# Scaling and splitting of token blocks interleaved with the modulation units

## The diff under test

Tables: the columns of `small` are put in another order. The first 210 columns (105 KB) are loaded at the start; the other 705.5 KB come in a second transfer, behind that of unit f 0. Token tiles are loaded by turns with the first three modulation units.

Order: on PE, ACT and DVE the squares, transposes, unit splits, products, joins and finishes of the modulation, and the scaling and splitting of the token blocks, are written in one interleaved order: blocks 0 and 1 after the first pair of units, and so on. The first gate product (f 0) is cut by blocks, and its first block is put before the last join.

Engines: VectorE makes the upper and the lower half of every block in `hT`; GpSimd no longer subtracts here, and copies the own tokens' two halves from `hT` to `hown`.

The diff, cut to its core:

```diff
@@ -49,12 +49,13 @@
 
 SMALL = {}
 _at = 0
-for _n, _w in (("cc", 2 * KB), ("bm", 3 * KB), ("ng", KB), ("lb", 4 * HEADS), ("gH", 1), ("gA", 1), ("gq", 1),
-               ("gk", DH), ("ident", P), ("sel", TOK), ("cosl", 4 * DH), ("sinl", 4 * DH),
-               ("coso", TOK), ("sino", TOK), ("parts", 2), ("pairs", P), ("rot", P), ("mf", NEAR), ("mb", NEAR)):
+for _n, _w in (("cc", 2 * KB), ("bm", 3 * KB), ("ng", KB), ("lb", 4 * HEADS), ("parts", 2), ("ident", P),
+               ("gH", 1), ("gA", 1), ("gq", 1), ("gk", DH), ("sel", TOK), ("cosl", 4 * DH), ("sinl", 4 * DH),
+               ("coso", TOK), ("sino", TOK), ("pairs", P), ("rot", P), ("mf", NEAR), ("mb", NEAR)):
     SMALL[_n] = slice(_at, _at + _w)
     _at += _w
 SMALL_COLS = _at
+SMALL_FIRST = SMALL["gH"].start
 
 
 
...
@@ -353,7 +355,7 @@
 
         def h_wait(eng, k):
 
-            eng.wait_ge(h_odd if k % 2 else h_even, k // 2 + 1)
+            eng.wait_ge(h_lo, k + 1)
 
         def raw_wait(eng, n):
 
...
@@ -391,13 +393,16 @@
 
         @block.sync
         def _(sp):
-            sp.dma_start(small[:], a["small"]).then_inc(small_in, 16)
-
-            for i in range(TILES // 2):
+            sp.dma_start(small[:, 0:SMALL_FIRST], a["small"][:, 0:SMALL_FIRST]).then_inc(small_in, 16)
+
+            def tokens_load(i):
                 sp.dma_start(xt[:, 2 * i:2 * i + 2, :],
                              a["tokens"][2 * i * P:(2 * i + 2) * P, :].rearrange("(t p) d -> p t d", p=P)
                              ).then_inc(x_in[i], 16)
+
             for n in range(len(UNITS)):
+                if n < TILES // 2:
+                    tokens_load(n)
                 before = BEFORE[n]
                 if before is not None:
 
...
@@ -412,6 +417,7 @@
                     sp.wait_ge(sum_ready, KB if RAW[n] == RING else 2 * KB)
                 sp.dma_start(raw_unit(n).rearrange("p k c -> p (k c)"), unit_source(n)).then_inc(raw_in[RAW[n]], 16)
                 if UNITS[n] == ("f", 0):
+                    sp.dma_start(small[:, SMALL_FIRST:], a["small"][:, SMALL_FIRST:]).then_inc(tables_in, 16)
                     sp.dma_start(masks[:], a["masks"]).then_inc(masks_in, 16)
                     sp.dma_start(lamq[:], a["lam"].rearrange("p (i d) -> p i d", d=DH)).then_inc(lam_in, 16)
...
@@ -438,6 +444,8 @@
 
                 o = OWN.index((what, u))
                 m = split_index(what, u)
+                if (what, u) == ("hq", 0):
+                    pe.wait_ge(own_ready, 1)
                 lo_wait(pe, m)
                 if o >= 2:
                     pe.wait_ge(prod_copied, o - 1)
...
@@ -531,22 +541,29 @@
                                   split_buffer(m)[:, :, k, cb * P:(cb + 1) * P], start=(k == 0), stop=(k == KB - 1))
                 last.then_inc(prod_ready, 1)
 
+            def gate_f_block(h, k):
+
+                def toks(part):
+                    return hT[:, k, part, :].rearrange("p (a b) -> p a b", b=TC)[:, 0::2, :]
+                w = split_buffer(split_index("f", h))
+                last = mm3(ps[0].rearrange("p (a b) -> p a b", b=TC), w[:, 0, k, 0:P], w[:, 1, k, 0:P],
+                           toks(0), toks(1), k == 0, k == KB - 1)
+                if k == KB - 1:
+                    last.then_inc(f_ready, 1)
+
+            def first_gate(k):
+
+                if k == 0:
+                    lo_wait(pe, split_index("f", 0))
+                h_wait(pe, k)
+                gate_f_block(0, k)
+
             def gate_f_logits(h):
 
-                m = split_index("f", h)
-                lo_wait(pe, m)
-                if h > 0:
-                    pe.wait_ge(f_copied, h)
-
-                def toks(k, part):
-                    return hT[:, k, part, :].rearrange("p (a b) -> p a b", b=TC)[:, 0::2, :]
-                w = split_buffer(m)
+                lo_wait(pe, split_index("f", h))
+                pe.wait_ge(f_copied, h)
                 for k in range(KB):
-                    if h == 0:
-                        h_wait(pe, k)
-                    last = mm3(ps[0].rearrange("p (a b) -> p a b", b=TC), w[:, 0, k, 0:P], w[:, 1, k, 0:P],
-                               toks(k, 0), toks(k, 1), k == 0, k == KB - 1)
-                last.then_inc(f_ready, 1)
+                    gate_f_block(h, k)
 
             def gate_b_logits(h):
 
...
@@ -589,17 +606,32 @@
                               start=True, stop=True)
                 last.then_inc(xT_ready, 1)
 
-            for t in range(4):
-                x_transposes(t)
+            x_transposes(0)
+            x_transposes(1)
             pe.wait_ge(sc_ready, 1)
-            for o, (_, u) in enumerate(MOD):
-                mod_product(u)
-                if o == 0:
-                    x_transposes(4)
-                    x_transposes(5)
-                if o > 0:
-                    mod_join(MOD[o - 1][1])
-            mod_join(MOD[-1][1])
+            mod_product(MOD[0][1])
+            x_transposes(2)
+            mod_join(MOD[0][1])
+            x_transposes(3)
+            mod_product(MOD[1][1])
+            x_transposes(4)
+            mod_join(MOD[1][1])
+            x_transposes(5)
+            mod_product(MOD[2][1])
+            mod_product(MOD[3][1])
+            mod_join(MOD[2][1])
+            mod_join(MOD[3][1])
+            mod_product(MOD[4][1])
+            mod_product(MOD[5][1])
+            mod_join(MOD[4][1])
+            mod_product(MOD[6][1])
+            mod_join(MOD[5][1])
+            mod_product(MOD[7][1])
+            mod_join(MOD[6][1])
+            first_gate(0)
+            mod_join(MOD[7][1])
+            for k in range(1, KB):
+                first_gate(k)
 
             def key_block(i):
 
...
@@ -825,11 +858,12 @@
 
             act.wait_ge(small_in, 16)
             f(modT[:, 0:KB, :], cc, ACT.Sigmoid).then_inc(sig_c, 1)
-            for t in range(TILES):
-                act.wait_ge(x_in[t // 2], 16)
-                link(f(sqx[:], xt[:, t, :], ACT.Square, accum_out=ssx[:, t:t + 1]))
-                if t % 2:
-                    act.sem_inc(ssx_ready, 1)
+
+            def squares(i):
+                act.wait_ge(x_in[i], 16)
+                for t in (2 * i, 2 * i + 1):
+                    link(f(sqx[:], xt[:, t, :], ACT.Square, accum_out=ssx[:, t:t + 1]))
+                act.sem_inc(ssx_ready, 1)
 
             def xT_copy(t):
                 act.wait_ge(xT_ready, t + 1)
...
@@ -847,25 +881,41 @@
                 f(htmp[:, k % 4, TL:T], src[:, TL:T], ACT.Identity, scale=modT[:, KB + k, 1:2],
                   bias=modT[:, k, 1:2]).then_inc(h_ready, 1)
 
-            n_mod = len(MOD)
-            for m in range(n_mod):
-                split_hi(m)
-                if m == 3:
-                    xT_copy(4)
-                    xT_copy(5)
-                if m >= 2:
-                    prod_copy(*MOD[m - 2])
+            def mod_hi(o):
+                split_hi(split_index(*MOD[o]))
+
+            squares(0)
+            mod_hi(0)
+            squares(1)
+            mod_hi(1)
+            prod_copy(*MOD[0])
+            squares(2)
+            mod_hi(2)
+            prod_copy(*MOD[1])
+            mod_hi(3)
+            xT_copy(4)
+            xT_copy(5)
             modulate(0)
+            mod_hi(4)
+            prod_copy(*MOD[2])
+            prod_copy(*MOD[3])
+            mod_hi(5)
             modulate(1)
-            prod_copy(*MOD[-2])
+            prod_copy(*MOD[4])
             modulate(2)
-            prod_copy(*MOD[-1])
+            mod_hi(6)
             modulate(3)
-            split_hi(n_mod)
-            for k in range(4, KB):
-                modulate(k)
-            for m in range(n_mod + 1, n_mod + SLOTS):
-                split_hi(m)
+            prod_copy(*MOD[5])
+            mod_hi(7)
+            prod_copy(*MOD[6])
+            split_hi(split_index("f", 0))
+            modulate(4)
+            modulate(5)
+            prod_copy(*MOD[7])
+            modulate(6)
+            modulate(7)
+            split_hi(split_index("hq", 0))
+            split_hi(split_index("hq", 1))
 
             act.wait_ge(lb_ready, 1)
             f(om[:], lbd[:], ACT.Sigmoid).then_inc(om_ready, 1)
...
@@ -1121,17 +1171,12 @@
                 v.tensor_tensor(modT[:, sc, :], modT[:, sc, :], bc(c["ng"][:, sh].unsqueeze(2), [P, 2, 2]),
                                 ALU.mult).then_inc(mod_final, 1)
 
-            def h_upper(k):
+            def h_parts(k):
                 dve.wait_ge(h_ready, k + 1)
-                v.tensor_copy(hown[:, k, 0, :], htmp[:, k % 4, 0:TOK])
                 v.tensor_copy(hT[:, k, 0, :], htmp[:, k % 4, :]).then_inc(h_hi, 1)
-
-            def h_lower_odd(k):
-                if k % 2:
-                    dve.wait_ge(h_hi, k + 1)
-                    v.tensor_tensor(hown[:, k, 1, :], htmp[:, k % 4, 0:TOK], hown[:, k, 0, :].bitcast(F32), ALU.subtract)
-                    v.tensor_tensor(hT[:, k, 1, :], htmp[:, k % 4, :], hT[:, k, 0, :].bitcast(F32),
```

(81 more changed lines are left out.)

## The program it belongs to

```python
mod = jax.nn.silu(c) @ w_mod[l] + b_mod[l]
shift, scale, gate = jnp.split(mod[:, None, :], 3, axis=-1)
mod_c = jax.nn.silu(c_ctx) @ w_mod[l] + b_mod[l]
shift_c, scale_c, gate_c = jnp.split(mod_c, 3, axis=-1)
h = _rms(x, norm_gain[l]) * (1.0 + scale) + shift
hc = _rms(ctx, norm_gain[l]) * (1.0 + scale_c) + shift_c
...
k_l = _apply_rope(_qk_heads(h @ _cols(W, "attn_k"), k_norm_gain[l]), cos, sin)
f_l = _log_forget(h @ _cols(W, "hgrn_f_fwd"), lb_f)
q_h = jax.nn.silu(h @ _cols(W, "hgrn_q")).reshape(B, T, H_HEADS, H_DK)
...
return (g_a * (ya @ w_ba) + g_h * (yh @ w_bh)) @ w_o
```

## Baseline

| what | value |
|---|---|
| time, median of 3 (lowest, highest) | 523.77 us (522.48, 524.12) |
| profiled execution: its time; span of the slowest core shown | 521.75 us; 520.2 us |
| busy over the span: PE, DVE, ACT, POOL | 475.5 (91%), 335.1 (64%), 240.7 (46%), 93.6 us (18%) |
| PE busy in 50 to 55, 55 to 60, 60 to 65 us | 2.41, 0.00, 4.51 us |
| granted clock of PE in the same stretches | 1.00, 0.60, 0.50 |
| DMA engines' busy share in 35 to 40, 50 to 55, 55 to 60 us | 0.95, 0.30, 0.00 |
| GB/s moved in 35 to 40 us | 320 |
| transfer of the tables `small` | 810.5 KB, 6.7 us from issue to landing |

### Its profile

The page is one execution under the profiler, slowest core; times in us unless marked ns, Lnnn a source line. Parts: engine busy times, 40 slices in busy tenths (PEclk is TensorE's granted clock), DMA queues, the critical chain, the costliest instruction groups (busy, mean ns, idle before and its releaser), DMA issues.

```text
span 520.2 us, 8818 instructions; the slowest of 8 cores (515.4 to 520.2 us)
## 1 busy us (share of the span) xinstructions
PE 475.5 (91%) x3224; PEld 427.6 (82%) x3224; DVE 335.1 (64%) x488; ACT 240.7 (46%) x334; POOL 93.6 (18%) x84
## 2 busy tenths in 40 slices
PE   0798389899999999999999999998999999989787
PEld 0775369798998888989989999996888988779777
DVE  1497995877668799688295757476563212486763
ACT  2687816832543544444263635264323102657561
POOL 0201410000000010000569761433000000024230
PEclk9999699999999999999999999999999999989798
DMA  7989146634344433546203131300314042867750
GB/s 223 335 300 312 44 130 258 220 123 161 122 179 148 161 122 122 201 163 222 103 25 140 43 121 55 108 1 1 110 54 163 21 162 82 261 224 228 254 167 20
DMA packets 12601, 76.60 MB, mean 147 GB/s; under 512 B 1360, under 2 KB 1808, under 8 KB 4880
## 3 DMA queue, kind: packets, MB, share of 16 engines
q1 hardware_dynamic: 12560, 76.05, 42.5%
HBM read 75.79 MB, written 0.26 MB: 146 GB/s over the span
## 4 chain that ended last, share of the span: by engine, by line
PE 75%; DVE 10%; issue 5%; ACT 4%; DMA 4%; POOL 1%; ACTq 0%; DVEq 0%; SPq 0%; POOLq 0%
PE PS L433 15%; PE PS L434 14%; PE PS L435 14%; PE PS L446 6%; PE PS L447 6%; DVE wsplit L1085 3%; PE PS L514 3%; PE PS L498 3%; PE PS L588 2%; PE PS L715 2%; PE PS L578 2%; DMA xt<-tokens 2%; DMA wraw_more<-w_units 2%; PE PS L530 2%; PE PS L577 2%
## 5 line engine op out<-in xcount | busy, mean ns | idle before, releaser
L1085 DVE TENSOR_TENSOR wsplit<-wraw,wsplit 128x2048 fp32r<-128x2048 f32 (+1 forms) x57 | 114.9, 2025 | 40.9 <-ACT wsplit L807 39.8
L807 ACT ACTIVATE wsplit<-wraw 128x2048 fp32r<-128x2048 f32 (+1 forms) x58 | 97.3, 1679 | 14.8 <-DMA wraw<-w_units 12.4
L433 PE MATMUL PS<-hT,wsplit 128*128 128x512 f32 (+1 forms) x192 | 70.9, 369 | 7.9 <-DVE wsplit L1085 7.8
L434 PE MATMUL PS<-hT,wsplit 128*128 128x512 f32 (+1 forms) x192 | 69.1, 360 | 0.0
L435 PE MATMUL PS<-hT,wsplit 128*128 128x512 f32 (+1 forms) x192 | 69.0, 359 | 0.0
L433 PE MATMUL PS<-wsplit,hT 128*128 128x256 f32 x192 | 55.3, 288 | 0.0
L435 PE MATMUL PS<-wsplit,hT 128*128 128x256 f32 x192 | 54.3, 283 | 0.0
L434 PE MATMUL PS<-wsplit,hT 128*128 128x256 f32 x192 | 54.3, 283 | 0.0
L446 PE MATMUL PS<-wsplit,hown 128*128 128x256 f32 x192 | 47.1, 285 | 1.7 <-DVE wsplit L1085 1.7
L433 PEld LDWEIGHTS PS<-hT,wsplit 128*128 128x128 f32 x192 | 37.0, 193 | 14.1 <-issue 9.2
L447 PE MATMUL PS<-wsplit,hown 128*128 128x256 f32 x192 | 46.1, 280 | 0.0
(11 more groups left out here) (253 smaller groups left out, 1044.6 us busy)
## 6 DMA issues: line engine op xcount, KB each, us to landing
wraw<-w_units SPq DMA_DIRECT2D x54, 1024.0 KB, 6.5
wraw<-w_f SPq DMA_DIRECT2D x8, 512.0 KB, 4.6
wraw<-w_b SPq DMA_DIRECT2D x8, 512.0 KB, 3.6
xt<-tokens SPq DMA_DIRECT2D x3, 1024.0 KB, 13.0
wraw_more<-w_units SPq DMA_DIRECT2D x3, 1024.0 KB, 10.4
wraw_tail<-w_units SPq DMA_DIRECT2D x3, 1024.0 KB, 7.5
small<-small SPq DMA_DIRECT2D x1, 810.5 KB, 6.7
xo<-x_own SPq DMA_DIRECT2D x1, 256.0 KB, 6.3
```

The costliest lines, as they stand in the source:

```text
L433: mm(dst, xh, yh, start=first, stop=False)
L434: mm(dst, xh, yl, start=False, stop=False)
L807: f(split_buffer(m)[:, 0, :, 0:w], raw_unit(n), ACT.Copy).then_inc(hi_ready, 1)
L1085: v.tensor_tensor(s[:, 1, :, 0:w], raw_unit(n), s[:, 0, :, 0:w].bitcast(F32), ALU.subtract).then_inc(lo_dve, 1)
```

## A guess before measuring

VectorE was taken to bound the stage until 70.9 us, TensorE nearly always busy after it. 2.9 us less VectorE work plus 5.5 us less idle time gave 8.4 us, so 515.4 us, between 511.0 and 520.0 us.

## Measured

The kernel now needs 0.74% less time.

| kernel | time, median (lowest, highest) | ratio to the kernel before, 95% interval |
|---|---|---|
| before | 523.53 us (522.38, 524.12) | |
| changed | 519.68 us (518.72, 521.16) | 0.9926 (0.9908 to 0.9944) |

The change gained 0.74%, 3.9 us, where 8.4 us were forecast; the time lies at the upper end of the forecast range. The profiled execution took 520.65 us, with a span of 519.1 us on its slowest core (core 2; before 520.2 us on core 3). The time is that of the slowest core; the mean span of the eight cores, over the runs that the ratios rest on and whose cores are on record, went from 518.57 to 515.95 us, 2.6 us less.

A forecast was written before the change was run, and what follows sets the result against it.

The forecast's parts named there:

- VectorE rid of GpSimd's collisions: VectorE's queue before the first own product: collided pieces, tiny operation and own-token pieces shrink or leave, four lower halves added; net 2.9 us less.
- The tables: Transfers at the start: 705 KB of tables come later, 2.2 us at 320 GB/s, within the 5.5 us of idle time.
- The idle time: VectorE's waits in the modulation: later tables, earlier start on weights, blocks 0 to 3 filling waits between units; 5.5 us removed.
- The gap of TensorE: TensorE ahead of the first gate product: it begins without the 7.84 us gap, at an undiminished clock.
- The rival in the prediction: VectorE's in-order queue: four rounds of product, copy, join, finish each wait 2.5 us more; 10 us back, 525 us; no separate chance.

## Review

### Why the prediction was right in its direction and wrong in its size

**The main cause of the measured gain.** The kernel became 3.9 us faster because two parts of the change gained 5.9 us together and the third lost 2.0 us. With the tables' second part late and VectorE making all the lower halves, but the work and the token transfers in their old order, the kernel took 517.41 us, a ratio of 0.9887 to the kernel before; the late tables alone gave 0.9951, 2.6 us, which leaves 3.3 us to VectorE's lower halves by difference. The interleaved order on top of both brought the ratio up to 0.9926. The mean span of the eight cores says the same: 518.57 us before, 513.40 us with the two parts in the old order, 515.95 us changed.

Below, the stage is measured to the first own product (the start of TensorE's first product with an own unit, hq 0): 69.4 us before, 67.0 us after, means of the eight cores of a profiled execution. VectorE's busy and idle time are counted from 12 us to there.

**VectorE rid of GpSimd's collisions: right.** The prediction took 2.9 us net from VectorE's work (collided pieces of 2.57 us become 0.95 us, four more lower halves are added). Measured from 12 us to the first own product, mean of eight cores, VectorE's busy time fell from 45.2 to 42.1 us, 3.1 us. The Trainium skill says in "SBUF — State Buffer", section "SBUF: two separate sides", that a VectorE instruction with two SBUF inputs and a GpSimd instruction that reads SBUF contend for a shared port pair, an exclusive lock that whichever starts first holds for its whole instruction. The traces agree: before, VectorE's subtraction of 2.57 us started 0.1 us behind GpSimd's and ended 0.8 us behind it, and after, GpSimd's copy of 0.30 us took 2.23 us when it started 0.2 us behind a VectorE split of 2.29 us.

**The tables: right.** The prediction expected 2.2 us for 705 KB moved out of the way; 2.5 us came back when the tables alone were put at the start again (522.17 against 519.68 us).

**The idle time: the step that failed.** The prediction said that the late tables, an earlier start on the weights and blocks 0 to 3 in the waits between units would take away 5.5 us of VectorE's idle time, 2.2 of them by the tables; for the other 3.3 us it gave an estimate and no sum. VectorE's idle time did not fall at all: 12.2 us before, 12.9 us after. The late tables alone lowered it to 10.6 us; in the old order with both other parts it was 10.9 us; so the interleaving added 2.0 us where about 3.3 us were to be taken away. By stretches (us, mean of eight cores; units 0 to 7 are the modulation's):

| VectorE idle | before | tables late alone | both other parts, old order | changed |
|---|---|---|---|---|
| 12 us to the end of unit 2's lower half | 7.3 | 5.4 | 5.3 | 5.3 |
| from there to the end of unit 7's | 3.7 | 4.0 | 4.1 | 4.4 |
| from there to the first own product | 1.2 | 1.2 | 1.5 | 3.1 |

The earlier start (unit 0 split from 14.6 us, not 21.0 us as in the old order with both parts) gained nothing over the late tables: VectorE waited between the first three units instead. The blocks placed between the later units took nothing off the waits there. And behind the last unit 1.6 us were added. On every core VectorE waited 1.67 us for block 6, which ScalarE can scale only when the last finish is done (core 2):

```profile
61.02 0.16 DVE L1171 TENSOR_TENSOR modT<-modT,small 128x4 f32<-128x4 f32 x1
62.85 0.56 DVE L1176 CAST hT<-htmp 128x768 fp32r<-128x768 f32 x1 [1.67 <-ACT htmp L881]
```

In the old order no core waited there: block 3, the split of f 0 and blocks 4 and 5 stood between the last finish and block 6. The interleaved order had used this work up before.

The waits of VectorE from 30 us to the first own product, of the old order with late tables and all lower halves on VectorE (core 0), and of the changed kernel (core 2), show the exchange (us in total, times, longest):

```profile
DVE wsplit L1111 <- ACT wsplit L827: 4.0, 4, 1.9
```

```profile
DVE hT L1176 <- ACT htmp L881: 4.7, 4, 1.7
DVE wsplit L1135 <- ACT wsplit L840: 1.2, 3, 0.9
DVE modT L1167 <- PE PS L482: 0.7, 1, 0.7
```

The waits for units became waits for scaled blocks. A block needs its pair's finish, and the finish needs product, copy and join, so a block written early in an in-order queue brings that round trip into the queue. ScalarE and VectorE of the changed kernel show it for unit 6 (core 2):

```profile
44.36 0.37 ACT L857 ACTIVATE prod<-PS 4x256 f32<-4x256 f32 x1 [2.77 <-PE PS L469]
44.64 0.80 ACT L880 ACTIVATE htmp<-xnT,modT 128x512 f32<-128x512 f32 x1
...
45.84 1.90 ACT L840 ACTIVATE wsplit<-wraw 128x2048 fp32r<-128x2048 f32 x1
```

```profile
41.17 2.29 DVE L1135 TENSOR_TENSOR wsplit<-wraw,wsplit 128x2048 fp32r<-128x2048 f32 x1
...
47.84 2.38 DVE L1135 TENSOR_TENSOR wsplit<-wraw,wsplit 128x2048 fp32r<-128x2048 f32 x1 [0.18 <-ACT wsplit L840]
```

ScalarE stood 2.77 us before the copy of product 4, then scaled block 2, and only then rounded unit 6; VectorE split unit 6 at 47.84 us, 6.7 us behind unit 5. By means of eight cores the last finish came at 59.4 us instead of 55.8 us before, though the first unit was split 8.4 us earlier (16.9 against 25.3 us).

**The half clock, which the prediction did not count there.** Of the 2.77 us, 1.5 come from the clock: product 4 took 3.5 us on core 2, at a granted clock of 0.50 (1.2 GHz), and 2.0 us on core 3 at 1.00, where ScalarE stood 1.24 us. TensorE's waits just ahead of it were the same on both cores (1.1 and 1.2 us). From the end of unit 4's lower half to the first own product, the two cores with product 4 at full clock took 26.6 us, the four with all of it at the half clock 28.2 us, and the mean is 27.6 us; in the old order all these products ran at full clock. So by this comparison about 1.0 us of the loss goes through the clock, and without it the blocks would have gained some 0.7 us between the units (an estimate: 4.4 less 1.0, against 4.1). With unit 6 alone moved ahead of blocks 1 to 3, VectorE's idle time in the middle stretch fell from 4.4 to 3.3 us and stayed 3.1 us in the last; the time of that kernel, 519.38 us, did not show the gain, and why is open. No run here put work back behind the last finish alone.

**The gap of TensorE: right, and worth nothing by itself.** The prediction expected the first gate product without its gap of 7.84 us, at full clock; the gap became 0.17 us and the clock in 60 to 65 us rose from 0.50 to 1.00. But with the old order put back the gap was 6.35 us again and the kernel 2.0 us faster: VectorE's chain set the first own product on seven of eight cores, and on the eighth the gate products came 0.2 us later. The half clock came earlier instead, at the modulation products, where it cost more.

**The rival in the prediction was partly right.** It named the rounds of product, copy, join and finish in VectorE's queue, at 2.5 us for each of four pairs, 10 us in all. They cost about 2 us of time, most plainly in the last round, where nothing was left to fill the wait.

### What to carry to other kernels

Filling an engine's waits with other work pays only if that work is ready, and if it is not missed where it came from. In an in-order queue a filler that depends on a round trip through other engines holds up what stands behind it, here the next link of the chain that makes the fillers ready; and what is moved forward no longer covers the last round trip (here 1.67 us on every core). The old order, with the chain's links first and the dependent work behind them, was 2.0 us faster. Keep ready work for the last round, and judge a new order by the limiting engine's idle time stretch by stretch up to the last link, not by how early the first piece starts. Test the parts of a combined change apart: here the order, the part with the largest forecast, was the one that lost.
